# Convolution windows copied by tiles into space of their own, Toeplitz blocks spread by 0/1 columns, the FFN's first projection down loaded behind the attention

## What was changed

- The gain is no longer broadcast by a DMA. A 128x256 input (the identity and the gain as 8x128) is loaded first, the gain is split into three bf16 parts, and 24 small matmuls with broadcast selector columns spread it over 128 partitions in PSUM.
- Row tiles 8 to 11 are turned on TensorE; only 12 to 15 use transposing DMAs.
- Halo rows and mixing weights move out of the windows' space. The windows of the first two channel groups are copied in a part for token tiles 0 and 1, one for tile 2 and the rest.
- The mask is loaded as 128x128 and broadcast, the mixing weights as bf16. The Toeplitz blocks are spread by multiplying with a 0/1 column per partition, over all 128 partitions, twice per group; for groups 0 and 2 on ScalarE. The zeroing by GpSimd goes.
- The first FFN weights for gate and up come in eight pieces instead of four, and the first projection down is loaded after the last attention weights have landed.

```diff
     return k
 
...
         eng.dma_start(out=k.win[c // 2][64:128, c % 2:c % 2 + n, g, lo:hi, :],
                       in_=k.aTT[64 * g:64 * g + 64, c:c + n, lo + 1:hi + 1, :]).then_inc(sem, 16)
 
-
-    b, n = k.r1.find("halo")
-    eng.wait_ge(b.full, n + 1)
-    eng.wait_ge(k.wsT.sem, k.wsT.count())
     last = 16 * (NT1 - 1)
-    eng.wait_ge(k.aT.sem, k.aT.count(NT1 - 2, 1))
-    own_block(0, 2, 0, last, k.ld_win01[g])
+    if part == "first":
+
+        eng.wait_ge(k.aT.sem, k.aT.count(NT1 - 3, 1))
+        own_block(0, 2, 0, last - 16, k.ld_win01[g])
+        block_before(0, 2, 1, last - 15, k.ld_win01[g])
+        return
+    if part == "third":
+        eng.wait_ge(k.aT.sem, k.aT.count(NT1 - 2, 1))
+        own_block(0, 2, last - 16, last, k.ld_win01[g])
+        block_before(0, 2, last - 15, last + 1, k.ld_win01[g])
+        return
     eng.wait_ge(k.aT.sem, k.aT.count("halo"))
-    block_before(0, 2, 0, last + 1, k.ld_win01[g])
+    block_before(0, 2, 0, 1, k.ld_win01[g])
     for c in range(2):
         eng.wait_ge(k.aT.sem, k.aT.count(NT1 - 1, c))
         block_before(c, 1, last + 1, 64, k.ld_win2[c][g])
```

```diff
+    sp.dma_start(out=k.idg[:], in_=k.idg_d).then_inc(k.ld_idg, 16)
     rows(0)
     rows(1)
-    sp.dma_start(out=k.gb1[:], in_=k.g_mix_d.partition_broadcast(128)).then_inc(k.ld_gb1, 16)
     rows(2)
     rows(3)
...
-
-    for g in range(8, NSUB):
+    windows(sp, k, 0, "first")
+
+    for g in range(12, NSUB):
         sp.wait_ge(k.hs.sem, k.hs.count(0, g))
-        sp.dma_start_transpose(out=k.hnT1[:, :, g * 128:(g + 1) * 128], in_=rows1(k, g)[:]).then_inc(k.tr_x[g - 8], 16)
-
-    windows(sp, k, 0)
+        sp.dma_start_transpose(out=k.hnT1[:, :, g * 128:(g + 1) * 128], in_=rows1(k, g)[:]).then_inc(k.tr_x[g - 12], 16)
+
+    windows(sp, k, 0, "third")
+    windows(sp, k, 0, "last")
...
-    for g in range(7):
+    for g in range(8):
         weights_landed(pool, k, g + 1)
-        if g < 4:
-            dst, sem, at = ((k.wg[0], k.ld_wg[0], 0), (k.wu[0], k.ld_wu[0], HID))[g // 2]
-            half = slice(4 * (g % 2), 4 * (g % 2) + 4)
-            pool.dma_start(out=dst[:, half, 0:G * 128], in_=wgu[:, half, at:at + G * 128]).then_inc(sem, 16)
-        else:
-            lo, hi = 2 * (g - 4), min(2 * (g - 4) + 2, G)
-            pool.dma_start(out=k.wd[0][:, lo:hi, :],
-                           in_=k.wd_d[lo * 128:hi * 128, :].rearrange("(g p) n -> p g n", p=128)).then_inc(k.ld_wd[0], 16)
+        dst, sem, at = ((k.wg[0], k.ld_wg[0], 0), (k.wu[0], k.ld_wu[0], HID))[g // 4]
+        pair = slice(2 * (g % 4), 2 * (g % 4) + 2)
+        pool.dma_start(out=dst[:, pair, 0:G * 128], in_=wgu[:, pair, at:at + G * 128]).then_inc(sem, 16)
+    weights_landed(pool, k, NSUB - 1)
+    for lo, hi in ((0, 3), (3, G)):
+        pool.dma_start(out=k.wd[0][:, lo:hi, :],
+                       in_=k.wd_d[lo * 128:hi * 128, :].rearrange("(g p) n -> p g n", p=128)).then_inc(k.ld_wd[0], 16)
...
-    pool.dma_start(out=k.wst_f[:], in_=k.wst_d).then_inc(k.ld_wst, 16)
+    pool.wait_ge(k.gsplit.sem, k.gsplit.count(2))
+    pool.dma_start(out=k.wsT_t[:], in_=k.wst_d).then_inc(k.ld_wst, 16)
     pool.dma_start(out=k.mask_f[:], in_=k.mask_d).then_inc(k.ld_mask, 16)
...
-    for i in range(2):
-        pool.memset(k.tbd_t[i][:].rearrange("p r c t -> p (r c t)").bitcast(F32), 0.0).then_inc(k.zero.sem, k.zero.hit(i))
+
     pool.memset(k.ones_b[:], 1.0).then_inc(k.ones.sem, k.ones.hit())
 
+    for g in range(4, 8):
+        b, n = k.r1.find("A1", g)
+        pool.wait_ge(b.full, n + 1)
+    pool.dma_start(out=k.w_uv[:, 0:4, :], in_=w_in_v[:, 0:4, 1024:2048]).then_inc(k.ld_win["uv0"], 16)
+
+    pool.wait_ge(k.rstd.sem, k.rstd.count("halo"))
+    pool.wait_ge(k.hs.sem, k.hs.count(0, 0))
...
+    windows(pool, k, 1, "first")
+
+    pool.wait_ge(k.tbda.sem, k.tbda.count(0, 1))
+    pool.dma_start(out=k.tc[:, 0], in_=k.tz_d[:, 2]).then_inc(k.ld_tz[1], 16)
+    windows(pool, k, 1, "third")
+    pool.wait_ge(k.tbd.sem, k.tbd.count(1, 1))
+    pool.dma_start(out=k.tc[:, 1], in_=k.tz_d[:, 3]).then_inc(k.ld_tz[2], 16)
     for i in range(4):
         pool.wait_ge(k.tr_x[i], 16)
     pool.dma_start(out=k.w_uv[:, 4:8, :], in_=w_in_v[:, 4:8, 1024:2048]).then_inc(k.ld_win["uv1"], 16)
-
```

```diff
             i.then_inc(b.full, 1)
 
-    pe.wait_ge(k.ld_ident, 16)
+    pe.wait_ge(k.idb.sem, k.idb.count())
+
+    pe.wait_ge(k.gsplit.sem, k.gsplit.count(2))
+    for hf in range(2):
+        b, n = k.r1.take("gain", hf)
+        for j in range(4):
+            sel = k.identb[0:8, 4 * hf + j:4 * hf + j + 1].broadcast_to([8, 128])
+            for m in range(3):
+                i = pe.matmul(b.t[:, j * 128:(j + 1) * 128], lhsT=sel, rhs=k.g8b[m][0:8, :], start=(m == 0), stop=(m == 2))
+        i.then_inc(b.full, 1)
...
-            if t < 2:
+            if t < 3:
                 made(k.r1, "A1", 4 * t + s)
             else:
-                pe.wait_ge(k.tr_x[4 * t + s - 8], 16)
+                pe.wait_ge(k.tr_x[s], 16)
...
+            if t == 1 and c in (1, 2):
+                A1(2, 2 * c - 2)
+                A1(2, 2 * c - 1)
...
-        pe.wait_ge(k.tbd.sem, k.tbd.count(ch, 3))
+        if ch in (0, 2):
+            pe.wait_ge(k.tbda.sem, k.tbda.count(ch, 1))
+        else:
+            pe.wait_ge(k.tbd.sem, k.tbd.count(ch, 1))
         for g in range(2):
-            pe.wait_ge(k.ld_win01[g], 32)
+            pe.wait_ge(k.ld_win01[g], 80)
             pe.wait_ge(k.ld_win2[ch][g], 32)
         for r in range(32):
```

```diff
+    def spread(ch, m):
+
+        if k.tbda.n:
+            act.wait_ge(k.tbda.sem, k.tbda.n)
+        i = act.activation(out=k.tbd_t[ch][:, :, :, 32 * m:32 * m + 32], in_=k.tc[:, 0, :, :, :],
+                           func=AF.Identity, scale=k.vec[:, 37 + m:38 + m])
+        i.then_inc(k.tbda.sem, k.tbda.hit(ch, m))
+
...
     square1(0)
+    finish(0, 0, 1)
     square1(1)
-    finish(0, 0, 2)
...
+            if t == 2 and c < 2:
+                act.wait_ge(k.ld_tz[0], 16)
+                spread(0, c)
+            elif t == 3 and c < 2:
+
+                if c == 0:
+                    act.wait_ge(k.ld_tz[1], 16)
+                    act.wait_ge(k.stat.sem, k.stat.n)
+                    act.wait_ge(k.hs.sem, k.hs.count(0, NSUB - 1))
+                    full(k.r1, "halo")
+                spread(2, c)
...
-    dve.wait_ge(k.ld_gb1, 16)
-
+    i = dve.memset(k.stath[:, 0:1], 1.0)
...
+    dve.wait_ge(k.ld_idg, 16)
+    i = dve.tensor_copy(out=k.identb[:], in_=k.idg[:, 0:128])
+    i.then_inc(k.idb.sem, k.idb.hit())
+    for m in range(3):
+        src = k.idg[0:8, 128:256] if m == 0 else k.g8r[m - 1][0:8, :]
+        if m > 0:
+            dve.wait_ge(k.gsplit.sem, k.gsplit.count("rest", m))
+        i = dve.tensor_copy(out=k.g8b[m][0:8, :], in_=src)
+        i.then_inc(k.gsplit.sem, k.gsplit.hit(m))
+        if m < 2:
+            dve.wait_ge(k.gsplit.sem, k.gsplit.count(m))
+            i = dve.tensor_tensor(out=k.g8r[m][0:8, :], in0=src, in1=k.g8b[m][0:8, :], op=ALU.subtract)
+            i.then_inc(k.gsplit.sem, k.gsplit.hit("rest", m + 1))
+    for hf in range(2):
+        b = full(k.r1, "gain", hf)
+        i = dve.tensor_copy(out=k.gb1[:, hf * 512:(hf + 1) * 512], in_=b.f32())
+        i.then_inc(b.out, 1)
+
+    for hf in range(2):
+        out(k.r1, "gain", hf)
...
-        dve.wait_ge(k.rstd.sem, k.rstd.count(0, g + 1 if g in (2, 3, 6, 7) else g // 2 * 2 + 2 if g < 8 else g // 4 * 4 + 4))
+        dve.wait_ge(k.rstd.sem, k.rstd.count(0, g + 1 if g in (0, 1, 2, 3, 6, 7) else g // 2 * 2 + 2 if g < 8 else g // 4 * 4 + 4))
...
     def expand(ch):
 
-        for q in range(4):
-            if q > 0:
-                dve.wait_ge(k.tbd.sem, k.tbd.count(ch, q - 1))
-            t0 = 32 * (q % 2)
-            i = dve.tensor_copy(out=k.tbd_t[ch][32 * q:32 * q + 32, :, :, t0:t0 + 32],
-                                in_=k.tc[32 * q:32 * q + 32, ch % 2, :, :, :])
-            i.then_inc(k.tbd.sem, k.tbd.hit(ch, q))
+        for m in range(2):
+            if m > 0:
+                dve.wait_ge(k.tbd.sem, k.tbd.count(ch, m - 1))
+            i = dve.tensor_scalar(out=k.tbd_t[ch][:, :, :, 32 * m:32 * m + 32], in0=k.tc[:, ch % 2, :, :, :],
+                                  scalar1=k.vec[:, 37 + m:38 + m], scalar2=None, op0=ALU.mult)
+            i.then_inc(k.tbd.sem, k.tbd.hit(ch, m))
...
+            if t == 1 and c >= 2:
+                transposed1(4 + 2 * c)
+                transposed1(5 + 2 * c)
             glu(t, c)
-            if t == 1 and c == 3:
-                dve.wait_ge(k.ld_tz[0], 16)
-                dve.wait_ge(k.zero.sem, k.zero.count(0))
-                expand(0)
+
...
-                i = dve.tensor_tensor(out=k.wsT_t[:], in0=k.wst_f[:], in1=k.mask_f[:], op=ALU.mult)
+                i = dve.tensor_tensor(out=k.wsT_t[:], in0=k.wsT_t[:], in1=k.mask_f[:].unsqueeze(1).broadcast_to([128, 8, 128]),
+                                      op=ALU.mult)
                 i.then_inc(k.wsT.sem, k.wsT.hit())
+
```

(104 more changed lines are left out.)

1 line of the change is left out of this document (removed).

## What the kernel has to compute

```python
hn = rmsnorm(h, norm_mix_g)
z = hn @ w_in + b_in                        # 1024 -> 2048
za, zg, zu, zv = jnp.split(z, 4, axis=-1)   # 512 columns each (written shorter here)
a = za * jax.nn.sigmoid(zg)                 # GLU
a = causal_depthwise_conv(a, conv_w, conv_b)        # width 31 along the tokens
conv = jax.nn.silu(layernorm(a, ln_g, ln_b))
v = layernorm(jax.nn.gelu(zv), ...)         # gMLP: masked 128x128 position mixing per head
gm = jax.nn.gelu(zu) * (tril(w_s) @ v + b_s)
h = h + jnp.concatenate([conv, gm], axis=-1) @ w_out
h = h + cross_attention(rmsnorm(h, norm_xa_g), mn, xa_wq, xa_wkv, xa_wo)   # 4 heads, 256 memory rows
h = h + (silu(g) * u) @ w_down              # g, u = rmsnorm(h, norm_ffn_g) @ w_gate_up, 2816 hidden
y = rmsnorm(h, final_norm_g)
```

## The kernel as it stood

| | |
|---|---|
| median of 3 runs | 858.88 us (858.26 to 888.13) |
| profiled execution | 859.84 us, span of its slowest core 858.8 us |
| spans of the 8 cores | 844.9 to 858.8 us |
| TensorE matmul busy | 801.3 us (93%) |
| VectorE / ScalarE / GpSimd busy | 440.6 / 292.7 / 86.7 us |
| DMA of the gain, 512 KB, second in its queue after two row tiles | 10.0 us from issue to landing |
| first scaling by the gain (VectorE) starts | 12.17 us |
| eight TensorE transposes of one row tile at full clock | 0.61 us |
| convolution's matmuls of one channel group | 3.8 us |
| one spreading copy, 32 partitions x 2,048 bf16 (4 per group) | 0.69 us |
| FFN weights' pieces of 640 KB during the attention | 8.9 and 9.9 us to landing |
| FFN's first projection down, three pieces during the attention | 6.7 us (512 KB) and 4.4 us (256 KB) |

### Profiler output for the unedited kernel

How to read it: one execution, slowest core, us unless ns; L and a number is a source line. 1 busy time by engine, 2 the same in 40 slices (tenths; PEclk the granted TensorE clock), 3 DMA queues, 4 the chain that set the end, 5 groups by cost and what they waited for, 6 DMA issues and landing times.

```text
span 858.8 us, 12508 instructions; the slowest of 8 cores (844.9 to 858.8 us)
## 1 busy us (share of the span) xinstructions
PE 801.3 (93%) x4119; PEld 383.5 (45%) x4192; DVE 440.6 (51%) x675; ACT 292.7 (34%) x575; POOL 86.7 (10%) x100
## 2 busy tenths in 40 slices
PE   1869889999999979999999999999999999999996
PEld 1424464444466434444444444444444444444443
DVE  2487476788746746676633323333233333325447
ACT  3482166567863534443111111111111111134444
POOL 6004232462000010000100001000010000000000
PEclk9998879999999989999999999999999999999999
DMA  9999933009792797454790008500085000002114
GB/s 193 287 214 156 211 62 66 1 2 194 135 168 44 130 158 126 79 111 78 116 162 1 1 1 122 99 1 1 1 123 99 1 0 1 1 1 98 50 73 172
DMA packets 86303, 75.98 MB, mean 88 GB/s; under 512 B 60928, under 2 KB 69376, under 8 KB 86112
## 3 DMA queue, kind: packets, MB, share of 16 engines
q0 software_dynamic: 21440, 42.11, 28.1%
q1 hardware_dynamic: 64800, 33.06, 17.9%
HBM read 82.01 MB, written 8.39 MB: 105 GB/s over the span
## 4 chain that ended last, share of the span: by engine, by line
PE 83%; DMA 8%; issue 3%; DVE 3%; ACT 2%; SPq 1%; POOL 1%; DVEq 0%; ACTq 0%; POOLq 0%
PE psA L601 40%; PE psB L601 39%; DMA sb_w_glu<-w_in 2%; DMA sb_hnT<-sb_hs 2%; DMA sb_h<-x 1%; DMA sb_win<-sb_aTT 1%; SPq L375 1%; PE psA L837 1%; PE psB L837 1%; ACT sb_junk L959 1%; PE psA L734 0%; PE psB L734 0%; PE psA L864 0%; DVE sb_ytmp L1421 0%; PE psB L864 0%
## 5 line engine op out<-in xcount | busy, mean ns | idle before, releaser
L1504 DVE TENSOR_TENSOR sb_h<-psB,sb_h 128x512 f32<-128x512 f32 x111 | 75.8, 690 | 63.9 <-PE psB L601 63.9
L959 ACT ACTIVATE sb_junk<-sb_h 128x1024 bf16<-128x1024 f32 x63 | 66.5, 1055 | 73.1 <-DVE sb_h L1504 53.6
L1637 DVE TENSOR_TENSOR sb_hmid<-psA,sb_sg 128x512 bf16<-128x512 f32 x45 | 31.1, 691 | 116.0 <-PE psA L601 106.3
L1207 ACT ACTIVATE sb_sg<-psB 128x512 f32<-128x512 f32 x44 | 26.3, 597 | 174.0 <-PE psB L601 168.8
L601 PE MATMUL psB<-sb_wd,sb_hmid 128*128 128x512 bf16 x353 | 85.0, 379 | 0.3
L601 PE MATMUL psA<-sb_hnT,sb_wu 128*128 128x512 bf16 x354 | 84.4, 379 | 0.4
L1207 ACT ACTIVATE sb_sg<-psA 128x512 f32<-128x512 f32 x44 | 26.2, 597 | 170.3 <-PE psA L601 170.3
L601 PE MATMUL psA<-sb_hnT,sb_wg 128*128 128x512 bf16 x346 | 82.3, 379 | 1.5 <-DMA sb_hnT<-sb_hs 1.1
L601 PE MATMUL psA<-sb_wd,sb_hmid 128*128 128x512 bf16 x339 | 82.3, 379 | 1.4 <-DVE sb_hmid L1637 1.1
L1637 DVE TENSOR_TENSOR sb_hmid<-psB,sb_sg 128x512 bf16<-128x512 f32 x43 | 29.7, 691 | 104.4 <-PE psB L601 101.2
L601 PE MATMUL psB<-sb_hnT,sb_wg 128*128 128x512 bf16 x344 | 82.4, 379 | 0.4
(11 more groups left out here) (192 smaller groups left out, 945.1 us busy)
## 6 DMA issues: line engine op xcount, KB each, us to landing
out<-sb_yb SPq DMA_DIRECT2D x15, 512.0 KB, 2.6
sb_h<-x SPq DMA_DIRECT2D x8, 512.0 KB, 12.8
sb_h<-x POOLq DMA_DIRECT2D x8, 512.0 KB, 37.1
sb_wg<-ffn_w_gate_up POOLq DMA_DIRECT2D x2, 1536.0 KB, 14.4
sb_wu<-ffn_w_gate_up POOLq DMA_DIRECT2D x2, 1536.0 KB, 22.1
sb_wd<-ffn_w_down POOLq DMA_DIRECT2D x2, 1536.0 KB, 28.7
sb_w_glu<-w_in POOLq DMA_DIRECT2D x4, 512.0 KB, 23.1
sb_w_uv<-w_in POOLq DMA_DIRECT2D x2, 1024.0 KB, 10.5
```

The lines of the kernel that those rows point to most:

```text
L959: i = act.activation(out=junk[:], in_=k.h[:, g, :], func=AF.Square, accum_out=k.stat_t[:, si, g:g + 1])
L1207: act.activation(out=k.sgb[m % 2][:], in_=b.f32(), func=AF.Silu).then_inc(b.out, 1)
L1504: i = dve.tensor_tensor(out=k.h[:, g, hf * 512:(hf + 1) * 512], in0=b.f32(), in1=k.h[:, g, hf * 512:(hf + 1) * 512], op=ALU.add)
L1637: dve.tensor_tensor(out=k.hmid[i % 2][:, c, :], in0=b.f32(), in1=k.sgb[m % 2][:], op=ALU.mult).then_inc(b.out, 1)
```

## Expected

The prediction took TensorE to bound the kernel and summed the waits the change shortens: 2.5 + 3 + 6 + 4.5 - 1.5 = 14.5 us saved, so 844 us, range 835 to 852 us.

## On the chip

New time over old: 0.990, so faster.

The changed kernel takes 849.74 us (median of 5 runs, 848.66 to 853.29) against 858.26 us before (5 runs): ratio 0.990, 95% interval 0.988 to 0.993. That is 8.5 us less, 1.0%, where 14.5 us were forecast. The profiled execution took 849.74 us, its slowest core 848.4 us.

A forecast was written before the change was run, and what follows sets the result against it.

The forecast's parts named there:

- the likeliest case: Whole kernel: time within 2% of the kernel before, chance 0.61; faster by over 2% had 0.36, slower 0.03.
- Convolution: At the convolution: the 4.2 us window wait ends, the last channel group's wait shrinks, its clock recovers a little; 6 us saved.
- Attention and FFN: In the attention: half-size weight pieces take most of a 4.6 us transposing-DMA wait and half-clock matmuls behind it; 4.5 us saved.
- the late projection down: Loaded behind the attention, it lands just before needed, but its traffic meets the FFN's row transposes; 1.5 us given back.
- Start: At the first scaled rows: without the 512 KB gain broadcast ahead of row tiles 2 and 3, about 2.5 us sooner.
- Token tiles 2 and 3: In the GLU: 6.0 us wait and 1.5 us slow clock saved, less 2.4 us turns and token tile 3's DMAs; 3 us net.

## Afterwards

### Why the prediction held, and where its sum was off

The forecast was 844 us with a range of 835 to 852 us and within 2% as the likeliest case; 849.7 us lies in the range. The sum of 14.5 us was 1.7 times what came, and one of its four parts had the wrong sign, so it is the width of the range that kept the forecast right.

Main cause of the measured gain: the convolution's windows are copied by tiles, so that TensorE no longer waits for them; the new loading of the FFN's first weights is the smaller part. With the windows in one piece again the kernel took 853.36 us, a ratio of 0.997 to the old kernel instead of 0.990, so that part carries about 5.6 of the 8.5 us. With the FFN's old loading as well it took 856.52 us, a ratio of 0.998, and nothing measurable was left. How the gain divides between the two is less sure than that they carry it: by the mean span of the cores (845.0 us) the windows in one piece cost 2.1 us, the old loading alone 0.5 us and both together 5.6 us.

- **Convolution, 6 us forecast: right.** TensorE's wait for the windows fell from 4.1 to 0.0 us and the convolution from 17.4 to 16.0 us (means over the cores), together 5.5 us. The reason given, that only small copies are left behind the last GLU tile, is what the run with one piece bears out: the wait came back on six of eight cores, 2.5 us as the mean over all eight.
- **Attention and FFN, 4.5 us forecast for smaller weight pieces, less 1.5 us for the late projection down: right on the mean of the cores, smaller in the time.** What follows the convolution fell by 3.3 us on average. The profiles fall into two groups: 734.8 us for the kernel before and for the one with the old loading and the windows in one piece (734.7 us with the old loading alone), 731.5 to 733.6 us for the five with the new loading. The wait inside the attention that the forecast named stands, with 2.5 to 4.6 us, on the four cores of the kernel before that end last (853.2 to 858.8 us), and on no core of the changed kernel. In the time of the slowest core the loading showed as about 1.5 us (0.992 against 0.990 with the old loading put back, intervals overlapping). With it alone put back that wait returned on one core of eight (4.2 us), with the windows in one piece as well on three (3.0 to 4.4 us); why on so few is not shown. The 1.5 us given back for the late projection down were not seen: the wait for the FFN's first rows is 2.0 us where it was 1.1 us (slowest cores), but with the old loading put back it is 2.1 us, too.
- **Start, 2.5 us forecast for rows that arrive earlier without the gain's DMA: mis-sized.** The first GLU matmul starts 0.6 us earlier on average (23.4 to 22.8 us). The slowest core before started at 24.9 us, but three of the others already at 21.1 to 21.6 us; the change made the cores alike (22.2 to 23.4 us) rather than early.
- **Token tiles 2 and 3, 3 us forecast (6.0 us of wait and 1.5 us of slow clock saved, 2.4 us for four turns on TensorE and some 2 us for the DMAs of token tile 3 given back): the step that failed.** The GLU stage became 2.1 us longer on average. The wait for token tile 2, 4.1 to 6.4 us on the eight cores, did end. But the turns of row tiles 8 to 11 have a fixed place between TensorE's GLU matmuls, and it reached them before VectorE had scaled the rows: two waits of 1.5 us, which the sum did not have. With the 2.4 us of turns they take most of what was saved: even where nothing landed late (GpSimd's queue held back, or the turns moved later) the stage took 71.3 us, 0.6 us less than before and not 3. The other 2.7 us are the late landing. On two of eight cores the clock fell to 0.50 behind the two waits for about 7 us, longer than on the others, and there the last transposing DMA of token tile 3 was issued 0.2 us ahead of a 512 KB load. It landed after 11.5 and 12.3 us, against 6.3 to 8.9 us on the others, TensorE waited 4.6 and 5.4 us, and the clock fell once more. I had named the four remaining transposing DMAs as a risk and priced it at too little, and had not seen that the windows by tiles bring their copies into the same stretch.

That the shared engines make this DMA late is shown: with GpSimd's load and copies held back until the transposing DMAs had landed, it landed in 3.3 us even on a core whose clock had fallen in the same way, no core waited, and the kernel took 847.41 us. With the turns moved later no core was late either (848.37 us), though the clock still fell to 0.50 for 3 to 4 us on every core. The mean span of the cores was 1.6 and 1.8 us below that of the changed kernel in these two runs (843.4 and 843.2 against 845.0 us); how much of the slowest core's time each is worth stays open within about 3 us, since the intervals overlap.

The part that failed in the sum can't be dropped, though. With row tiles 8 to 11 turned by transposing DMAs again the kernel took 866.14 us, 0.8% slower than the old one: the waits for token tile 3 grew to 10 to 24 us. Turning rows on TensorE does not gain by itself here (it was among what was left at the ratio of 0.998); it makes room for the windows by tiles.

On shared DMA engines the Trainium skill, "DMA: Bandwidth & Descriptors", section "Queues, rings and completion order", says that each DMA engine takes turns, packet by packet, between the queues that have work for it. The landings fit that, though they do not show the turns themselves: the same transposing DMA landed in 3.3 us with the other queue held back and in 11.5 us with it busy.

### What to carry to other kernels

When a copy can be split and started earlier, look at what else uses the DMA engines in the stretch that it moves into, above all DMAs that the bottleneck engine waits for: here the split carried about 5.6 us of the gain with four of eight transposing DMAs taken out of the way, and with all eight beside it the kernel was 15 us slower. Hold bulk loads with slack back by a wait for the landing of the urgent DMA: here that ended TensorE's wait of 4.6 and 5.4 us on the two late cores. For a metric of the slowest core, look at all cores: the two late ones (848.2 and 848.4 us, the others up to 846.1 us) set the time, and only the comparison with the cores in time showed what had set them off.

### What the runs showed of the hardware that was not expected

- The same short waits had different prices on different cores: behind two waits of about 1.5 us each, the same program kept a granted clock of 1.00 on one core, ran at 0.50 for 3 to 4 us on five and for about 7 us on two.
- A transposing DMA of one row tile (128x1024 bf16) takes 3.1 to 3.3 us from issue to landing with GpSimd's load and copies held back, and up to 31.0 us beside window copies, loads and other transposing DMAs; SyncE, which issues one in about 1.25 us in the changed kernel, needed up to 20.4 us for one there.
- Under half a microsecond lies between landing in time and landing late: with a 512 KB load issued 0.6 to 0.7 us behind it, it landed after 5.5 to 9.4 us (35 cores of five kernels), with the load 0.2 to 0.3 us behind after 11.5 to 15.6 us (the five cores that had been at half clock for about 7 us). The two go together in these profiles; no run set that distance by itself.
